# First attention's compressed branch as a side job of the other two branches, its inner layers in two halves of TensorE's columns

### Which function is being tuned?

```python
def compress_blocks(kv, pe, w1, w2):                 # 31 blocks of 32 tokens, stride 16
    ...
    blocks = blocks + pe[None, None, :, None, :]
    flat = blocks.transpose(0, 1, 3, 2, 4).reshape(b, n_cmp, g, CMP_BLOCK * dh)
    return jax.nn.gelu(flat @ w1) @ w2               # w1 2048x256, w2 256x64
...
kc = rmsnorm(compress_blocks(k_c, cmp_pe_k, cmp_w1_k, cmp_w2_k), k_norm_g)
vc = compress_blocks(v_c, cmp_pe_v, cmp_w1_v, cmp_w2_v)
s_c = jnp.einsum('bsgrd,bcgd->bgrsc', q, kc).astype(jnp.float32) + bias_c
p_c = masked_softmax(s_c, dist_c >= 0, axis=-1)
o_cmp = jnp.einsum('bgrsc,bcgd->bsgrd', p_c, vc)
...
o = gt[..., 0:1] * o_cmp + gt[..., 1:2] * o_slc + gt[..., 2:3] * o_win
```

### Which lines change?

The compressed branch's scores, softmax and products become a second side job of the attention, in front of the RWKV projections and on the same single PSUM bank. Each of the two groups is padded from 31 to 32 blocks; keys and values of both groups stand block-diagonally, so that one product serves both, and the softmax takes two row tiles at a time (rows 3 and 0, then 2 and 1). The products of the two inner layers (keys, values) alternate, each in its own half of TensorE's output columns, and their transposition is moved between the third and fourth query products. The other branches' scores wait for their own query tile rather than for the end of the stage, and the pads are set on GpSimd before the bias is stored. In the merge the diff only writes a constant of 1 out.

```diff
-NB = NG * NC
+NB = 32
...
-            pe.wait_ge(before, B.ready())
+            pe.wait_ge(before, B.ready(h))
...
-        M.win = K.sb(ctx, "cmp_win", [P, 2, NG, NC, CB // 2])
-        M.hid = K.mixed[0:NB, 9:13, :]
-        M.actT = K.sb(ctx, "cmp_actT", [P, 4, NB])
-        M.kcT, M.vc = K.sb(ctx, "kcT", [P, NB]), K.sb(ctx, "vc", [P, NG, DH])
-        M.bias_c = K.sb(ctx, "bias_c", [P, TT, NH, 32])
-        M.pc, M.pcT = K.sbs(ctx, "cmp_p", TT, [P, NH, 32]), K.sbs(ctx, "cmp_pT", TT, [P, 2, P])
-        M.st, M.coef = K.sb(ctx, "cmp_stat", [P, TT, 3, NH]), K.sb(ctx, "cmp_coef", [P, TT, NH])
+        M.win = K.sb(ctx, "cmp_win", [P, 2, NG, NB, CB // 2])
+        M.hid = K.mixed[:, 9:11, :].rearrange("p q (i n) -> p (q i) n", i=2)
+        M.actT = K.sb(ctx, "cmp_actT", [P, 2, 2, NG * NB])
...
-    A.bias_ready = lambda: K.end(M.S)
+    A.bias_ready = lambda: K.at("nsa", "bias skewed")
...
-        B.ready = lambda: K.end(M.S)
+        B.ready = lambda h: [K.at("nsa", "normed", 2 + h % NR), K.at("nsa", "vs", "out"), K.at("nsa", "vw", "out")]
...
-        dve.wait_ge(at("nsa", "weighted", br, i))
+        dve.wait_ge(at("nsa", "weighted", br, i), at("compressed", "o", i))
...
+ROW_ORDER = 3, 0, 2, 1
+def compressed_memory(K, ctx):
+    C = Box()
+    C.S, C.name = Sems(K, "compressed"), "compressed"
+    C.tmp = K.sbs(ctx, "cmp_tmp", 3, [P, DH])
+    C.key, C.v = K.sb(ctx, "cmp_key", [P, NG * NB]), K.sb(ctx, "cmp_v", [P, 4 * DH])
+    C.bias = K.sb(ctx, "cmp_bias", [P, TT, NH * NB])
+    C.p = [K.mixed[:, 11 + half, :] for half in range(2)]
+    x = K.x[:, :, :].rearrange("p t d -> p (t d)")
+    C.pT = [x[:, 2816 + half * S:2816 + (half + 1) * S] for half in range(2)]
+    C.st = K.sb(ctx, "cmp_stat", [P, 2, 3, 2 * NH])
+    C.gate = K.sb(ctx, "cmp_gate", [P, TT, NH])
+    return C
+def compressed_tensor(pe, K):
+    M, C, done, at, ring = K.nsa, K.nsa.C, K.done, K.at, "one side bank"
+    head_sum_tensor(pe, K, C, 0, DH, ring)
+    yield
+    yield
+    for half in range(2):
+        b, before = K.take(ring, "compressed", "score", half)
+        pe.wait_ge(before, at("compressed", "key", 1))
+        for j in range(2):
+            i = ROW_ORDER[2 * half + j]
+            for r in range(NR):
+                m = pe.matmul(b[:, (j * NR + r) * DH:(j * NR + r + 1) * DH], M.qT[:, r, i * P:(i + 1) * P], C.key[:, :])
+        m.then_inc(*done(C.S.pe, "compressed", "score", half))
+        yield
+        yield
+    for half in range(2):
+        b, before = K.take(ring, "compressed", "turn", half)
+        pe.wait_ge(before, at("compressed", "prob", half))
+        for q in range(4):
+            m = pe.transpose(b[:, q * P:(q + 1) * P], C.p[half][:, q * P:(q + 1) * P], K.c("ident"))
+        m.then_inc(*done(C.S.pe, "compressed", "turned", half))
+        yield
+        yield
+    for n, i in enumerate(ROW_ORDER):
+        b, before = K.take(ring, "compressed", "value", i)
+        pe.wait_ge(before, at("compressed", "copied", n // 2), at("compressed", "v", 3))
+        for q in range(2):
+            lo = (n % 2 * 2 + q) * P
+            m = pe.matmul(b[:, q * 256:(q + 1) * 256], C.pT[n // 2][:, lo:lo + P], C.v[:, :])
+        m.then_inc(*done(C.S.pe, "compressed", "value", i))
+        yield
+        yield
+def compressed_scalar(act, K):
+    C, done, at = K.nsa.C, K.done, K.at
+    head_scale_scalar(act, K, C, 0, DH)
+    yield
+    yield
+    for half in range(2):
+        act.wait_ge(at("compressed", "less", half))
+        act.activation(C.p[half], C.p[half], ACT.Exp).then_inc(*done(C.S.act, "compressed", "prob", half))
+        yield
+        yield
+    for half in range(2):
+        act.wait_ge(at("compressed", "turned", half))
+        act.activation(C.pT[half], K.place.get(("compressed", "turn", half), K.banks[0])[:, :], ACT.Copy).then_inc(
+            *done(C.S.act, "compressed", "copied", half, frees=[("compressed", "turn", half)]))
+        yield
+        yield
+    for i in ROW_ORDER:
+        yield
+        yield
+def compressed_vector(dve, K):
+    M, C, done, at = K.nsa, K.nsa.C, K.done, K.at
+    def heads(ap):
+        return ap.rearrange("p (q n) -> p q n", n=NB)
+    def over(half):
+        sm_, rc = C.st[:, half, 1, :], C.st[:, half, 2, :]
+        dve.wait_ge(at("compressed", "prob", half))
+        dve.tensor_reduce(sm_, heads(C.p[half]), ALU.add).then_inc(*done(C.S.dve, "compressed", "sum", half))
+        dve.wait_ge(at("compressed", "sum", half))
+        dve.tensor_scalar(sm_, sm_, 1e-30, ALU.max).then_inc(*done(C.S.dve, "compressed", "floor", half))
+        dve.wait_ge(at("compressed", "floor", half))
+        dve.reciprocal(rc, sm_).then_inc(*done(C.S.dve, "compressed", "over", half))
+        dve.wait_ge(at("compressed", "over", half), at("compressed", "gate", TT - 1))
+        dve.tensor_tensor(rc, rc, C.gate[:, 2 * half:2 * half + 2, :].rearrange("p j h -> p (j h)"), ALU.mult).then_inc(
+            *done(C.S.dve, "compressed", "coef", half))
+    raw, _, e = head_slots(C.tmp, 0)
+    dve.wait_ge(at("compressed", "scale", 0), at("compressed", "key zero"))
+    for g in range(NG):
+        rows, cols = slice(g * DH, (g + 1) * DH), slice(g * NB, (g + 1) * NB)
+        dve.scalar_tensor_tensor(C.key[rows, cols], raw[rows, cols], C.gain[rows, :], e[rows, cols], ALU.mult, ALU.mult).then_inc(
+            *done(C.S.dve, "compressed", "key", g))
+    yield
+    dve.wait_ge(at("compressed", "bias set"), at("nsa", "bias skewed"), at("nsa", "gate", "out"))
+    for n, i in enumerate(ROW_ORDER):
+        col = P * i + P - CB
+        m = min(NC, col // CS + 1)
+        (pstep, p_), (hstep, h_), _ = M.big[:, :, :].ap
+        first = M.big[:, :, col:col + 1]
+        src = bass.AP(tensor=first.tensor, offset=first.offset, ap=[[pstep, p_], [hstep, NR], [NR * hstep, NG], [-CS, m]])
+        dve.tensor_copy(C.bias[:, n, :].rearrange("p (r g n) -> p r g n", r=NR, g=NG)[:, :, :, 0:m], src).then_inc(
+            *done(C.S.dve, "compressed", "bias", n))
+        dve.tensor_scalar(C.gate[:, n, :].rearrange("p (r g) -> p r g", r=NR),
+                          M.gate[:, i, 0:3 * NH:3].rearrange("p (g r) -> p r g", g=NG), K.c("valid_c")[:, i:i + 1], ALU.mult).then_inc(
+            *done(C.S.dve, "compressed", "gate", n))
+    yield
+    for half in range(2):
+        if half:
+            over(0)
+        s, mx = C.p[half], C.st[:, half, 0, :]
+        dve.wait_ge(at("compressed", "score", half), at("compressed", "bias", 2 * half + 1))
+        dve.tensor_tensor(s, K.place.get(("compressed", "score", half), K.banks[0])[:, :],
+                          C.bias[:, 2 * half:2 * half + 2, :].rearrange("p j c -> p (j c)"), ALU.add).then_inc(
+            *done(C.S.dve, "compressed", "biased", half, frees=[("compressed", "score", half)]))
+        dve.wait_ge(at("compressed", "biased", half))
+        dve.tensor_reduce(mx, heads(s), ALU.max).then_inc(*done(C.S.dve, "compressed", "max", half))
+        dve.wait_ge(at("compressed", "max", half))
+        dve.tensor_tensor(heads(s), heads(s), spread(mx, NB), ALU.subtract).then_inc(*done(C.S.dve, "compressed", "less", half))
+        yield
+        yield
+    over(1)
+    for half in range(2):
+        yield
+        yield
+    for n, i in enumerate(ROW_ORDER):
+        dve.wait_ge(at("compressed", "value", i), at("compressed", "coef", n // 2))
+        dve.tensor_tensor(M.o[:, i, :].rearrange("p (g r d) -> p r g d", g=NG, r=NR),
+                          K.place.get(("compressed", "value", i), K.banks[0])[:, :].rearrange("p (r g d) -> p r g d", r=NR, g=NG),
+                          spread(C.st[:, n // 2, 2, n % 2 * NH:(n % 2 + 1) * NH].rearrange("p (r g) -> p r g", r=NR), DH, 3),
+                          ALU.mult).then_inc(*done(C.S.dve, "compressed", "o", i, frees=[("compressed", "value", i)]))
+        yield
+        yield
...
     b, before = K.take("banks", "nsa", "hidden")
-    pe.wait_ge(before)
-    for j in range(2):
-        v1 = K.place["weights", "nsa w1", j][:, :].rearrange("p (m n) -> p m n", m=16)
-        wj = M.win[:, j, :, :, :].rearrange("p g n m -> p (g n) m")
-        pe.wait_ge(at("weights", "nsa w1", j), at("nsa", "window", j, 1))
-        sums(pe, b[0:NB, j * 256:(j + 1) * 256], lambda k: wj[:, :, k], lambda k: v1[:, k, :], CB // 2).then_inc(
-            *done(S_.pe, "nsa", "hidden", j, frees=[("weights", "nsa w1", j)]))
+    v1 = [K.place["weights", "nsa w1", j][:, :].rearrange("p (m n) -> p m n", m=16) for j in range(2)]
+    wj = [M.win[:, j, :, :, :].rearrange("p g n m -> p (g n) m") for j in range(2)]
+    pe.wait_ge(before, at("nsa", "window pad"), [at("weights", "nsa w1", j) for j in range(2)], at("nsa", "window", 1, NG - 1))
+    for k in range(CB // 2):
+        for j in range(2):
+            i = pe.matmul(b[j * DH:(j + 1) * DH, 0:CHID], wj[j][:, :, k], v1[j][:, k, :], start=(k == 0), stop=(k == CB // 2 - 1))
+    i.then_inc(*done(S_.pe, "nsa", "hidden", frees=[("weights", "nsa w1", j) for j in range(2)]))
```

(161 more changed lines are left out.)

### What did one profiled run look like?

How to read it: one execution, slowest core, us unless ns; L and a number is a source line. 1 busy time by engine, 2 the same in 40 slices (tenths; PEclk the granted TensorE clock), 3 DMA queues, 4 the chain that set the end, 5 groups by cost and what they waited for, 6 DMA issues and landing times. The chain is left out here.

```text
span 1836.8 us, 25071 instructions
## 1 busy us (share of the span) xinstructions
PE 1680.8 (92%) x10411; PEld 1077.8 (59%) x10411; DVE 754.9 (41%) x1510; ACT 545.4 (30%) x960; POOL 80.9 (4%) x97
## 2 busy tenths in 40 slices
PE   6988999869999998999999999899997949999994
PEld 3645455549956677888888885344643743333331
DVE  2124334565362335553554542492345351222123
ACT  1242223631241223552442422532434101111110
POOL 0000000000000000110100100000000011000001
PEclk9996999989999998999999999999998969999997
DMA  5730130010041343214222142110211247999984
GB/s 161 207 88 13 35 126 1 1 47 3 4 139 53 131 142 100 93 51 133 92 92 81 35 139 98 46 48 1 80 59 50 103 184 269 392 398 391 379 340 165
DMA packets 124857, 228.13 MB, mean 124 GB/s; under 512 B 25196, under 2 KB 75894, under 8 KB 120648
## 3 DMA queue, kind: packets, MB, share of 16 engines
q1 hardware_dynamic: 113596, 202.19, 31.4%
q0 software_dynamic: 5728, 12.63, 2.0%
q10 hardware_dynamic: 5420, 11.71, 1.7%
HBM read 267.36 MB, written 21.01 MB: 157 GB/s over the span
## 5 line engine op out<-in xcount | busy, mean ns | idle before, releaser
L379 PE MATMUL bank<-hT,w 128*128 128x512 f32 (+4 forms) x640 | 205.4, 479 | 8.5 <-DVE dsa_tmp L487 7.5
L384 PE MATMUL bank<-h_hi,cut 128*128 128x512 f32 x464 | 184.4, 398 | 2.4 <-DVE h_lo L442 2.4
L385 PE MATMUL bank<-h_lo,cut 128*128 128x512 f32 x464 | 181.5, 391 | 0.0
L386 PE MATMUL bank<-h_hi,cut 128*128 128x512 f32 x464 | 181.4, 391 | 0.0
L379 PEld LDWEIGHTS bank<-hT,w 128*128 128x128 f32 (+3 forms) x640 | 99.1, 181 | 108.2 <-issue 97.7
L1799 DVE TENSOR_TENSOR cut<-w,cut 128x1024 fp32r<-128x1024 f32 x96 | 113.1, 1221 | 41.3 <-ACT cut L1792 41.3
L1792 ACT ACTIVATE cut<-w 128x1024 fp32r<-128x1024 f32 x96 | 96.1, 1047 | 82.7 <-PE bank L386 76.3
L1180 PE MATMUL bank<-hT,w 128*128 128x512 f32 x224 | 106.0, 612 | 7.2 <-ACT x_res L1195 6.9
L384 PEld LDWEIGHTS bank<-h_hi,cut 128*128 128x128 f32 x464 | 87.8, 189 | 22.5 <-DVE h_lo L442 2.7
L385 PEld LDWEIGHTS bank<-h_lo,cut 128*128 128x128 f32 x464 | 87.7, 189 | 19.5 <-issue 1.7
L386 PEld LDWEIGHTS bank<-h_hi,cut 128*128 128x128 f32 x464 | 87.7, 189 | 18.4
(11 more groups left out here) (511 smaller groups left out, 2642.8 us busy)
## 6 DMA issues: line engine op xcount, KB each, us to landing
wd<-in_w_exp_down SPq DMA_DIRECT2D x48, 1024.0 KB
w<-in_w_exp_gate SPq DMA_DIRECT2D x48, 512.0 KB, 9.4
w<-in_w_exp_up SPq DMA_DIRECT2D x48, 512.0 KB, 11.6
w<-in_w_up SPq DMA_DIRECT2D x22, 1024.0 KB, 7.6
w<-in_w_in SPq DMA_DIRECT2D x6, 2048.0 KB, 8.7
slot_out<-n_h ACTq DMA_DIRECT2D x24, 512.0 KB
w<-in_w_in SPq DMA_DIRECT2D x9, 1024.0 KB, 8.6
w<-in_w_out SPq DMA_DIRECT2D x4, 2048.0 KB, 8.0
```

The lines of the kernel that those rows point to most:

```text
L379: i = pe.matmul(out, lhs(k), rhs(k), start=(k == 0), stop=(k == n - 1))
L384: pe.matmul(out, lhsT[0], rhs[0], start=start, stop=False)
L385: pe.matmul(out, lhsT[0], rhs[1], start=False, stop=False)
L386: return pe.matmul(out, lhsT[1], rhs[0], start=False, stop=stop)
```

### What were the times without the change?

| | |
|---|---|
| median of 3 runs | 1839.96 us (1839.96 to 1842.3) |
| the profiled execution, its time | 1838.62 us |
| its span | 1836.8 us |
| TensorE (PE) busy | 1680.8 us, 92% |
| TensorE weight loads (PEld) | 1077.8 us, 59% |
| VectorE (DVE) | 754.9 us, 41% |
| ScalarE (ACT) | 545.4 us, 30% |
| GpSimd (POOL) | 80.9 us, 4% |
| granted TensorE clock, mean | 0.951 |

### Faster or slower?

The edit saved 0.66% of the run time.

The changed kernel takes 1828.13 us (1823.75 to 1830.4, 5 runs) against 1839.96 us before (1836.92 to 1842.3, 5 runs): ratio 0.9934, 95% interval 0.9918 to 0.9949. Measured again beside two of the experiments it was 1823.05 us, ratio 0.9918 (0.9904 to 0.9932). By these ratios it is faster by 12 to 15 us.

What follows compares the result with a forecast made beforehand. It took TensorE to bound the attention, busy nine tenths or more, with the compressed branch serial ahead of it. Terms -24 - 6 + 11.5 + 6 = -12.5 us gave 1827 us, range 1815 to 1838.

Steps and rivals of the forecast that it cites:

- The branch leaves the serial path: Between the first attention's projections and its 35 steps: the compressed branch no longer runs there alone, some 24 us saved.
- The inner layers: Two inner layers, 16.6 us one after the other, should take about 10 us side by side: 6 us saved.
- The moved work comes back on TensorE: In the attention, TensorE pays for sixteen score products, eight transpositions and eight value products: about 11.5 us added.
- Waits at the hand-overs: Side job's nine steps on one bank, through VectorE and ScalarE, first score waiting for the key's norm: 6 us added.
- the rival: TensorE waits some 2.5 us at each of nine hand-overs, inner layers win nothing: +10 us, 1850 us; slower given 0.07.

### Why was the prediction right?

The main cause of the 12 us is twofold, in about equal shares, and with both in place the move adds nothing. The inner layers side by side in TensorE's columns, put alone into the kernel before, gave a ratio of 0.9957 and brought the first product behind the attention 6.0 us earlier. The compressed branch in its wide form, but still run alone ahead of the other branches and with the layers in turn, gave 0.9953 and also 6.0 us. Both together, with the branch still alone, gave 0.9911. The change as it is, with the branch as a side job of the attention, gave 0.9934 and 0.9918 in two measurements.

The prediction was 1827 us; 1828.13 us was measured, inside the range and on the side forecast. Its sum was -24 - 6 + 11.5 + 6 = -12.5 us. Term by term:

- The branch leaves the serial path, -24 us. The other branches' first score came 34.7 us earlier, 161.07 to 126.38 us, of which the layers' earlier end is 96.2 - 88.5 = 7.7 us; the rest is 27.0 us. Right in kind, and 3 us too small.
- The inner layers, -6 us. The group took 8.7 us in place of 16.6, which ended it 7.7 us earlier; put in alone they moved the first product behind the attention by 6.0 us. Right. The reasoning, that products of 64 columns side by side overlap as those of the expert layers do, was tried: the same products in the same halves of the columns, but all of one layer ahead of the other, took 15.5 us. The Trainium skill, page "TensorEngine Tiling (Array Packing)", section "Performance Considerations", gives two tiles of columns for a stationary side of 64 or fewer; the trace agrees, 16.6 to 8.7 us. That the two overlap only where neighbours in the stream lie in different halves is what the 15.5 us show.
- The moved work comes back on TensorE, +11.5 us. It was 11.8 us: scores 5.6, values 4.3, transpositions 1.2, the norm's sum 0.7. The first half of the scores took 3.65 us at a granted clock of 0.50 and the second 1.94, as the clock rose; transpositions were cheaper than feared.
- Waits at the hand-overs, +6 us. Mis-sized: 10.5 us between the attention's first score and the first compressed one alone, 8.4 of them for the key. ScalarE issued eleven transfers, two exponentials and two table loads ahead of it. Some 2 us of the 10.5 are not new, since before the change TensorE idled 1.79 and 0.36 us right behind its first score. With the key's norm taken together with the last query's, that wait was gone and the first product behind the attention came 6.6 us earlier. From the first compressed score to the job's last product at 169.7 us TensorE's timeline shows no idle time over 0.43 us, so the rival, 2.5 us at each of nine hand-overs and 1850 us, did not happen; the whole price was paid once, at the start.

By the measured terms -27.0 - 7.7 + 11.8 + 10.5 = -12.4 us, and the first product behind the attention moved 11.9 us (342.65 to 330.72). The savings were 4.7 us larger than forecast and the costs 4.8 us; that these errors met is luck.

One step of the reading was wrong though the sum was right: that the rest of the gain, -24 + 11.5 + 6 = -6.5 us, comes from taking the branch off the serial path. With the branch alone ahead of the attention, wide, and the layers side by side, the first score came 25.9 us later than in the changed kernel and the stretch from there to the first product behind the attention was 26.6 us shorter; the end was 0.7 us earlier. With the layers in turn the same pair of kernels ended 2.7 us apart, again with the side job behind, and at ratios of 0.9956 beside and 0.9953 alone. The wait for the key does not explain this away: run alone, the job waited 8.38 us for it as well. What the prediction never priced is the wide form in place. It shortens the branch only from 19.7 to 17.4 us (scores' start to the other branches' first score), and with it the clock stood at 2.4 GHz from about 155 us, where it had stood at 1.2 GHz until about 170: that score took 1.13 us in place of 2.08, and with the two groups behind it 3.1 us were won. Another 0.9 us came from a row's transfer that ScalarE now issued 3.2 us ahead of that score and no longer 2.5 us behind its start. The clock's share is read from the traces and was not tried by itself. In the changed kernel about as much comes about in another way: its clock is 0.50 from 125 to 145 us, while TensorE waits for the key, and the first score takes 2.08 us again; there the 27.0 us of earlier start, less 11.8 us of moved products and 10.5 us of waits, leave 4.7 us.

What stays open: the narrow form as a side job was not run, so what the move is worth without the wide form is not known; nor was the branch run alone with the key's norm early. Also, the whole times of the parts (0.9957 and 0.9953 are 7.9 and 8.6 us) are somewhat more than the 6.0 us at the attention's end. Their intervals reach down to 5.5 and 6.4 us, so this may be scatter of later stages, whose length varied by 2.4 us between two executions of one kernel.

### What carries over to other kernels?

Before a serial stretch is moved beside another stage, ask whether that stage has room on the engine that bounds it: here TensorE was busy for nine tenths there, and 25.9 us of earlier start came back as 26.6 us of longer stage. Make the stretch itself cheaper first, with fewer and wider products and with narrow products alternating between halves of the columns. A side job whose first input stands behind another engine's queue stops an in-order engine at once, so its first input belongs ahead of the stage.

### What was not expected of the hardware?

Products in two halves of the columns gain by their order alone: 9.0 us alternating and 15.1 us in turn, same shapes and same places, at granted clocks of 0.58 and 0.59 in the first five microseconds. And a stretch of small products with waits, at 1.2 GHz, can cost in the next stage too: with the branch alone, that stage's first score took 2.08 us at 1.2 GHz behind the narrow products and 1.13 us at 2.4 GHz behind the wide ones.
